# Scratch rows in memory by chunk and partition, sample queries times states as rounded halves, and two output buffers for the sample states

## The chip, the cores and the metric

One core of a Trainium2 chip (trn2). The metric is device time of one launch in microseconds; the median of three runs counts.

## The reference

One inference step of a two-layer decoder, with the same weights for a prompt (1 sequence of 1024 tokens) and for samples (8 sequences of 8 tokens, with stored states). All data are float32 and D = 1024.

- Layer 1, retention: h = RMSNorm(x); h @ w_in (1024 x 6144) gives q, k (4 heads of 256), v and a gate (4 heads of 512); q and k are rotated by position (rope). Per head S_t = g S_{t-1} + k_t^T v_t and o_t = q_t S_t, computed by chunks of 128 tokens for the prompt. For a sample sequence b the part of its stored state is `cross = (q_b @ S_b) * g^(t+1)`, and the new state is g^8 S_b + k^T v. Then o is normed, gated with silu, multiplied by w_out (2048 x 1024) and added to x.
- Layer 2, a Mamba-2 mixer: in-projection, a convolution over four tokens, a chunked recurrence over 32 heads, norm by groups, out-projection, added. A last RMSNorm ends it.

Outputs are both groups' y, the new states and the last rows before the convolution.

## The kernel before, in words

Six stages follow each other: projection of layer 1 (`phase_heads`, the "head" of the run in the first 100 us), retention (`phase_retention`), its output stage (`phase_mix`, p2), projection, convolution and recurrence of layer 2 (`phase_ssd`), and its output stage (`phase_mix`, p4). Between them rows pass through scratch tensors in HBM: `ret_proj` (6144 x 1088), `g1T` and `g2T` (2048 x 1088), all stored feature by feature with 1088 tokens (1024 of the prompt, 64 of the samples) in a row. A load of one chunk of 128 tokens thus reads 512 bytes per feature.

Most products run on rounded halves: an operand x is rounded to the type float32r (hi), and lo = x - hi is rounded too; hi*hi + hi*lo + lo*hi replaces one product in full float32. ScalarE rounds, VectorE subtracts.

`phase_heads` (line 99) works through 24 pairs of 128-column tiles of w_in with Strassen's scheme of seven products (Winograd's form: `ORDER`, `SPLIT`), 168 matmuls of 272 columns a pair (line 246). Ahead of it, ten tiles of tokens are loaded, normed (line 452), turned on TensorE (line 261) and split into the seven operands of x: `first_half` for tiles 0 to 4, `second_half`, `high_sums` and `low_sums` for tiles 5 to 9; GpSimd makes one of the operands, S4 (lines 415, 418). Pair 0 runs between and behind these tiles (`first_pair`). VectorE combines the seven products of each pair (lines 495 to 527), rotates the first eight pairs (`rope`, lines 538 to 546, six operations a half) and prepares the next pair's weights (lines 428 to 433 and 444). In every engine the order is written out by hand, and engines meet by semaphores: in the second pair TensorE waits ahead of its second product for the sum that line 527 makes for the pair before. SP stores finished tiles, two per pair, from two buffers, and loads the weights of pair u + 2.

`phase_retention` (line 625) loops over 4 heads and 8 chunks. For a chunk c TensorE turns v and k of the next chunk (lines 821, 828), makes the state's increment (line 885), sums of squares (line 848), y (lines 897, 900), the next chunk's scores (line 835), and then the sample part `sample(h, c)` for sequence c (the one of c = 0 comes in the pass of c = 1):

```
for k in ks:
    cols = qm_cols[:, at:min(at + P, NK * DB * NS)]
    nc.tensor.matmul(cr_ps[0:cols.shape[1], :], cols, s_in[:, s, k, :], ...)
```

`qm` holds the sample queries spread with zeros, so that sequence c adds only into its own 8 rows of `cr_ps` (line 860). The new state's increment follows in halves (lines 866, 867). ScalarE copies v and k by tokens (`prepare`, lines 941, 943), masks the sample keys (line 963), squares y (line 969), takes the sums (line 975) and issues the store of the sample state. VectorE adds states (line 1096 for samples, into one buffer, after the store before has ended; line 1113 for the prompt), gates y (line 1090) and decays scores (line 1084). GpSimd spreads `qm` (lines 1060, 1063), decays queries (line 1045) and adds squares. SP's queue in the pass of chunk c: the state of c + 1 (line 747), four loads of chunk c + 4 (line 718), the store of the gated chunk (line 754), the sums (line 758), and at c = 2 five loads of the next head's samples (line 730). In the last head SP also loads w_out, and ScalarE and VectorE split it (lines 2256, 2262).

`phase_mix` (line 2270) loads `g1T` or `g2T` in four parts a chunk (line 2314), scales, splits and multiplies (line 2372).

## Time and profile before

| | us |
|---|---|
| median of three runs | 2268.73 (2264.75 to 2270.7) |
| the profiled execution | 2267.79 |
| its span, first to last instruction | 2266.0 |
| TensorE busy | 2089.3 |
| VectorE busy | 1270.8 |
| ScalarE busy | 856.6 |
| GpSimd busy | 384.2 |
| mean granted TensorE clock | 0.964 of full speed |

In the profile PE is TensorE (PEld its weight loads), DVE VectorE, ACT ScalarE, POOL GpSimd; SPq and ACTq are the queues that issue DMAs. Busy times of engines run side by side, so they don't add up to the span. A row of the timeline shows the start, the duration, the engine, the line and the tiles written and read; matmuls overlap, so what one costs is the distance of the starts in an unbroken series. In brackets stands the idle time ahead of an instruction and what ended it.

### The profile page before, as it was taken

What the parts mean: (1) busy time and instruction counts of PE and PEld (TensorE: products, weight loads), DVE (VectorE), ACT (ScalarE), POOL (GpSimd) and SP (SyncE); (2) the same over time, 40 slices, a digit from 0 to 9 for tenths busy, and PEclk for the clock granted to TensorE, in tenths of its full rate; (3) what the DMA queues carried; (4) which work ended last, traced back from release to release, by engine and by line L of the source; (5) the groups of instructions that cost most, each with busy time, mean ns of one, the idle gap of its engine ahead of it and who ended that gap; (6) DMA issues with size and microseconds to landing.
All of it is one profiled execution on the core that took longest, in us unless ns stands there. A gap on an engine that the chain in (4) does not pass through costs nothing. (4 is left out here: it accounts for less than half of the span.)

```text
span 2266.0 us, 42099 instructions
## 1 busy us (share of the span) xinstructions
PE 2089.3 (92%) x14126; PEld 1897.3 (84%) x14126; DVE 1270.8 (56%) x1912; ACT 856.6 (38%) x1905; POOL 384.2 (17%) x572
## 2 busy tenths in 40 slices
PE   3999999999699997999698999999999999957998
PEld 3999999999467665888498999999999999855886
DVE  7899655666234346323144767685757676663331
ACT  6212212322222234323144545454545445463331
POOL 1000000000122211000001434242433334320000
PEclk8899999999899998999899999999999999988999
DMA  4133233231788798344332333333333332365340
GB/s 146 62 110 111 101 114 96 97 105 68 214 243 253 238 275 293 103 113 131 87 103 61 78 86 90 80 85 79 96 85 82 84 99 76 77 194 155 109 126 28
DMA packets 423239, 273.95 MB, mean 121 GB/s; under 512 B 116433, under 2 KB 389041, under 8 KB 423017
## 3 DMA queue, kind: packets, MB, share of 16 engines
q1 hardware_dynamic: 374902, 242.77, 37.2%
q10 hardware_dynamic: 48144, 28.76, 4.2%
q8 instruction: 102, 1.67, 0.3%
q14 instruction: 91, 0.75, 0.1%
HBM read 184.59 MB, written 86.88 MB: 120 GB/s over the span
## 5 line engine op out<-in xcount | busy, mean ns | idle before, releaser
L1438 PE MATMUL p3acc_ps<-xn2hi,p3whi 128*128 128x272 f32 x1536 | 462.9, 301 | 20.5 <-DVE xn2lo L2152 14.3
L1438 PE MATMUL p3acc_ps<-xn2lo,p3whi 128*128 128x272 f32 x1536 | 447.1, 291 | 0.0
L1438 PE MATMUL p3acc_ps<-xn2hi,p3wlo 128*128 128x272 f32 x1536 | 447.0, 291 | 0.0
L246 PE MATMUL p1ps<-x1hi,w1hi 128*128 128x272 f32 x1344 | 391.3, 291 | 4.2 <-DVE y1out L527 4.2
L246 PE MATMUL p1ps<-x1hi,w1lo 128*128 128x272 f32 x1344 | 390.5, 291 | 0.0
L246 PE MATMUL p1ps<-x1lo,w1hi 128*128 128x272 f32 x1344 | 389.5, 290 | 0.0
L1438 PEld LDWEIGHTS p3acc_ps<-xn2hi,p3whi 128*128 128x128 f32 x1536 | 293.8, 191 | 21.8 <-DVE xn2lo L2152 14.4
L1438 PEld LDWEIGHTS p3acc_ps<-xn2lo,p3whi 128*128 128x128 f32 x1536 | 294.1, 191 | 0.2
L1438 PEld LDWEIGHTS p3acc_ps<-xn2hi,p3wlo 128*128 128x128 f32 x1536 | 293.5, 191 | 0.0
L246 PEld LDWEIGHTS p1ps<-x1hi,w1hi 128*128 128x128 f32 x1344 | 255.8, 190 | 4.4 <-issue 4.4
L246 PEld LDWEIGHTS p1ps<-x1hi,w1lo 128*128 128x128 f32 x1344 | 255.9, 190 | 0.0
L246 PEld LDWEIGHTS p1ps<-x1lo,w1hi 128*128 128x128 f32 x1344 | 255.8, 190 | 0.0
L2023 DVE SCALAR_TENSOR_TENSOR p3zb<-p3mid,params,p3zb 128x1112 f32<-128x1112 f32 x96 | 138.1, 1439 | 31.6 <-ACT p3zb L1651 18.8
L1916 POOL TENSOR_TENSOR s_gn<-s_yd,p3zb 128x256 f32<-128x256 f32 (+1 forms) x72 | 67.3, 935 | 319.8 <-DVE s_yd L2096 299.0
L364 ACT ACTIVATE y1sums<-p1ps 128x544 f32<-128x544 f32 x24 | 15.0, 625 | 273.1 <-PE p1ps L246 273.1
L2372 PE MATMUL p2acc<-w2hi,p2ghi 128*128 128x512 f32 (+1 forms) x288 | 92.2, 401 | 10.4 <-DVE p2glo L2466 10.4
L2372 PE MATMUL p4acc<-w4hi,p4ghi 128*128 128x512 f32 (+1 forms) x288 | 90.1, 395 | 12.3 <-DVE p4glo L2466 12.3
L1639 ACT ACTIVATE p3mid<-p3acc_ps 128x272 f32<-128x272 f32 x96 | 38.1, 397 | 144.7 <-PE p3acc_ps L1438 144.3
L2372 PE MATMUL p2acc<-w2lo,p2ghi 128*128 128x512 f32 (+1 forms) x288 | 91.3, 398 | 0.0
L2372 PE MATMUL p2acc<-w2hi,p2glo 128*128 128x512 f32 (+1 forms) x288 | 91.3, 398 | 0.0
L2372 PE MATMUL p4acc<-w4hi,p4glo 128*128 128x512 f32 (+1 forms) x288 | 89.8, 393 | 0.0
L2372 PE MATMUL p4acc<-w4lo,p4ghi 128*128 128x512 f32 (+1 forms) x288 | 89.5, 392 | 0.0
(287 smaller groups left out, 4053.6 us busy)
## 6 DMA issues: line engine op xcount, KB each, us to landing
ret_proj<-y1out SPq DMA_DIRECT2D x48, 544.0 KB, 2.7
w1raw<-in_ret_w_in SPq DMA_DIRECT2D x48, 512.0 KB, 5.0
p3raw<-in_ssm_w_in SPq DMA_DIRECT2D x48, 512.0 KB, 4.4
r_vg<-ret_proj SPq DMA_DIRECT2D x64, 256.0 KB, 3.6
r_sin<-in_state_ret SPq DMA_DIRECT2D x32, 512.0 KB, 5.9
out_ret_sample<-r_sout ACTq DMA_DIRECT2D x32, 512.0 KB, 6.0
s_cr<-sums SPq DMA_DIRECT2D x64, 256.0 KB, 3.3
r_qk<-ret_proj SPq DMA_DIRECT2D x64, 128.0 KB, 2.4
```

Of the source, the lines that this page charges most:

```text
L246: last = nc.tensor.matmul(bank[:, 2 * at + i, 0:HB], w[s][:, idx, k, :], x[:, idx, k, i * HB:(i + 1) * HB], start=(k == 0 and j == 0), sto ...
L364: nc.scalar.activation(s1, slot(0), ACT.Copy).then_inc(s1_done, 1)
L1438: last = nc.tensor.matmul(pr_ps[:, n % 2, 0:TB], wt[:, j % 2, k, :], x[:, k, b * TB:(b + 1) * TB], start=(k == 0 and i == 0), stop=(k == K ...
L1639: last = nc.scalar.activation(mid[:, j % 2, TAP - 1 + b * TB:TAP - 1 + (b + 1) * TB], src, ACT.Copy)
L1916: nc.gpsimd.tensor_tensor(gn[:, slot(c), :, 0:width(c)], yd[:, :, 0:width(c)], zb[par][:, ZS:NT6, cols(c)], ALU.mult).then_inc(q["gated"], 1)
L2023: nc.vector.scalar_tensor_tensor(zb[par][:, j, 0:PW], mid[:, j % 2, w:w + PW], params[:, bass.ds(channel(G, j), 1), w], zb[par][:, j, 0:PW ...
L2372: last = nc.tensor.matmul(acc[0:r, t % 2, cols], x[:, t % 2, k, 0:r], wt[:, k, cols], start=(k == 0 and j == 0), stop=(k == KI - 1 and j = ...
```

## The change

- Scratch tensors: `ret_proj` becomes `ret_qk` (per head and chunk, partition, 2 rows, 128 tokens) and `ret_vg` (v and gate together), with tensors of their own for the samples; `g1T` and `g2T` become (chunk, partition, 16 rows, 128 tokens). A chunk of q or k is 1 KB in one piece per partition, v and gate 4 KB, a gated chunk 2 KB (1 KB in layer 2). A chunk of retention is loaded with three DMAs; the projection stores a tile with two, in pieces of 512 bytes.
- Sample queries times states: ScalarE rounds the state (`state_high`) and the queries (`queries_high`), VectorE and GpSimd make the low halves; `qm` holds high halves in rows 0 to 63 and low halves in 64 to 127 of a sequence's 128 columns, and four float32r products per sequence replace two float32 products. `s_hi` and `s_lo` lie in the room of the last two blocks of `whi`. The two halves of `cr_ps` are added in the product with `pairs` (two identities on top of each other).
- Sample states out: two buffers with a semaphore each.
- The head of `phase_heads`: pair 0 is computed as 8 plain units of 24 matmuls (2 tiles by 4 blocks of 272 tokens), beginning once three tiles are there; ScalarE copies their results out. The operands S1 to S4 of x are made for whole blocks of 272 tokens behind the tile loop, and pair 1 is the first in Strassen's scheme, with an order of its own. Pair 0's two ropes and pair 1's first one stand in VectorE's list for pair 1 (`second_pair`), ahead of the line-527 sum of pair 1.

The core of the diff:

```diff
-    XB, TP = 4, 3
+    XB, TP = 3, 3
-    ORDER_0 = (0, 2, 5, 1, 4, 3, 6)
+    ORDER_1 = (0, 2, 5, 3, 1, 4, 6)
...
-                        sp.dma_start(out[bass.ds((2 * u + j) * P, P), :], C[s][:, j, :]).then_inc(stored[s], 16)
+                        if kind == "rope":
+                            chunks, rows = (x[bass.ds(u, 1), ..., j, :] for x in qk_out)
+                        else:
+                            at = (0 if kind == "copy" else 4) + 2 * s + j
+                            chunks, rows = (x[bass.ds(v - kinds.index(kind) // 2, 1), ..., at, :] for x in vg_out)
+                        sp.dma_start(chunks.rearrange("o c p t -> p (o c) t"),
+                                     C[s][:, j, 0:SEQ].rearrange("p (c t) -> p c t", t=P)).then_inc(stored[s], 16)
+                        sp.dma_start(rows.rearrange("o p t -> p (o t)"), C[s][:, j, SEQ:T]).then_inc(stored[s], 16)
...
+                def unit(b, j):
+                    n, h, i = 2 * b + j, b // 2, b % 2
+                    pe.wait_ge(w_low, j + 1)
+                    pe.wait_ge(x22 if h else xa, NH if i else HB // P + 1)
+                    if n >= 2:
+                        pe.wait_ge(taken, n - 1)
...
+                    for t in range(4):
+                        turn(t)
+                    unit(0, 0)
+                    turn(4)
+                    unit(0, 1)
+                    turn(5)
+                    turn(6)
+                    unit(1, 0)
+                    turn(7)
+                    unit(1, 1)
+                    turn(8)
+                    turn(9)
+                    for b in range(2, 4):
+                        for j in range(2):
+                            unit(b, j)
...
             def _(pool):
+                pool.wait_ge(s2_raw, NT - NH)
+                pool.wait_ge(mm, 7)
+                for i in range(2):
+                    at = slice(i * HB, (i + 1) * HB)
+                    nc.gpsimd.tensor_tensor(xr[:, S4, :, at], rawA[:, 1, :, at], xr[:, S2, :, at], ALU.subtract).then_inc(s4_raw, 1)
...
+                def second_pair():
+                    take_c11(1, 0, 1, 2)
+                    low_sum(S1, 0, xs1, 5)
+                    low_sum(S1, 1, xs1, 6)
+                    add_weights(2, 0)
+                    low(2, 0, SPLIT[0:3])
+                    take_u2(1, 5, 0)
+                    take_u3(1, 5, 1)
+                    take_u4(1, 6, 2)
+                    take_c22(1, 1, 6, 2)
+                    take_c21(1, 1, 3, 3)
+                    low(2, 0, SPLIT[3:7])
                     dma_wait(dve, tables_in, 2)
-                    dve.wait_ge(s4_raw, NT - NH)
                     rope(0, 0, 1)
+                    rope(0, 0, 0)
+                    rope(1, 1, 1)
...
+                add_weights(1, 1)
+                low(1, 1, SPLIT)
+                add_first(0)
+                add_first(1)
+                low_sum(S3, 0, xs3, 1)
+                low_sum(S3, 1, xs3, 2)
...
+                    for dst, src in ((qk[:, c % SL, 0:NK, :], one(qk_in[0], h)), (qk[:, c % SL, NK:2 * NK, :], one(qk_in[0], RH + h)),
+                                     (vg[:, c % SL, :, :], one(vg_in[0], h))):
+                        sp.dma_start(dst, src[c]).then_inc(q[f"in{c % SL}"], 16)
...
-                    pe.wait_ge(q[f"sin{s}"], 16 * (4 * h + c // 2 + 1) + B)
-                    ks = range(NK) if c < NCH - 1 else range(NK)[::-1]
+                    pe.wait_ge(q["s_lo"], 8 * h + c + 1 + B)
+                    for k in range(NK):
+                        for part in (s_hi, s_lo):
+                            last = nc.tensor.matmul(cr_ps[:, :], qm[:, k, c * P:(c + 1) * P], part[:, k, :],
+                                                    start=(c == 0 and k == 0 and part is s_hi),
+                                                    stop=(c == NCH - 1 and k == NK - 1 and part is s_lo))
+                    last.then_inc(q["cr_mm"], 1)
...
+                def state_high(h, c):
+                    act.wait_ge(q[f"sin{c % 2}"], 16 * (4 * h + c // 2 + 1) + B)
+                    act.wait_ge(q["cr_mm"], 8 * h + c + B)
+                    nc.scalar.activation(s_hi, s_in[:, c % 2, :, :], ACT.Copy).then_inc(q["s_hi"], 1)
...
                             prepare(*after(h, c))
                         if c:
+                            state_high(h, c)
                             take_sums(h, c - 1, P)
...
                             samples_by_tokens(h)
+                            queries_high(h)
+                            state_high(h, 0)
...
-                    dve.wait_ge(q["stored"], 16 * (8 * h + c) + B)
-                    nc.vector.scalar_tensor_tensor(s_out[:, :, :], s_in[:, s, :, :], rcol[:, bass.ds(h, 1), 3],
+                    dve.wait_ge(q[f"stored{s}"], 16 * (4 * h + c // 2) + B)
+                    nc.vector.scalar_tensor_tensor(s_out[:, s, :, :], s_in[:, s, :, :], rcol[:, bass.ds(h, 1), 3],
...
+                def state_low(h, c):
+                    dve.wait_ge(q["s_hi"], 8 * h + c + 1 + B)
+                    nc.vector.tensor_tensor(s_lo, s_in[:, c % 2, :, :], s_hi, ALU.subtract).then_inc(q["s_lo"], 1)
...
                             sample_state(h, c - 1)
+                            state_low(h, c)
...
-                    sp.dma_start(gr[:, t % 2, ks(i), 0:rows[t]], g_v[:, ks(i), t * P:t * P + rows[t]]
+                    sp.dma_start(gr[:, t % 2, ks(i), 0:rows[t]], (g_dram[0][t] if t < NCH else g_dram[1])[:, ks(i), :]
```

## Rows read from the trace of the kernel before

**Rows 1.** The page's list of engines: busy us, share of the span, instructions
```profile
PE 2089.3 (92%) x14126; PEld 1897.3 (84%) x14126; DVE 1270.8 (56%) x1912; ACT 856.6 (38%) x1905; POOL 384.2 (17%) x572
```

**Rows 2.** List of waits of TensorE: who waited for whom, us in total, times, longest
```profile
PE p1ps L261 <- DVE x1in L452: 36.7, 9, 8.3
...
PE r_vps L821 <- DMA r_vg<-ret_proj: 15.5, 1, 15.5
```

**Rows 3.** Windows: busy us of each engine, granted clock (PEclk), DMA share, GB/s
```profile
100.00:200.00 100.00, 100.00 (x797) 100.00 (x796) 92.23 (x141) 21.90 (x40) 0.00 (x0) 1.00 0.29 98
666.00:740.00 74.00, 70.62 (x395) 51.37 (x394) 28.58 (x36) 20.53 (x47) 15.06 (x29) 0.98 0.81 241
```

**Rows 4.** Timeline, VectorE, first pairs of the head: start us, us, operation
```profile
82.99 0.72 DVE L527 TENSOR_TENSOR y1out<-p1ps,y1sums 128x544 f32<-128x544 f32 x1
...
106.44 0.72 DVE L527 TENSOR_TENSOR y1out<-p1ps,y1sums 128x544 f32<-128x544 f32 x1
...
127.58 0.72 DVE L527 TENSOR_TENSOR y1out<-p1ps,y1sums 128x544 f32<-128x544 f32 x1
```

**Rows 5.** Timeline, TensorE, one chunk of a retention head
```profile
698.54 0.61 PE L835 MATMUL r_misc<-r_qk 128*128 128x128 f32 x4
698.99 1.88 PE L860 MATMUL r_cr<-r_sin,r_qm 128*128 128x512 f32 x4
...
700.94 0.40 PE L867 MATMUL r_sb<-r_vlo,r_ktm 128*128 128x512 f32 x1
701.17 0.40 PE L866 MATMUL r_sb<-r_vhi,r_ktm 128*128 128x512 f32 x1
...
702.07 0.38 PE L828 MATMUL r_misc<-r_ident,r_qk 128*128 128x128 f32 x2
...
706.91 0.61 PE L835 MATMUL r_misc<-r_qk 128*128 128x128 f32 x4
```

**Rows 6.** Timeline, VectorE and then SP, around the same chunk
```profile
700.60 0.28 DVE L1084 TENSOR_TENSOR r_sc<-r_misc,r_dec 128x128 f32<-128x128 f32 x1
...
696.46 0.40 SPq L730 DMA_DIRECT2D r_qs<-ret_proj  x1
...
700.25 0.37 SPq L747 DMA_DIRECT2D r_sin<-in_state_ret  x1
...
712.87 0.40 SPq L747 DMA_DIRECT2D r_sin<-in_state_ret  x1
```

**Rows 7.** Groups by line: ScalarE, then VectorE: busy us, mean ns, idle before
```profile
L2256 ACT ACTIVATE w2hi<-w2raw,hn 128x1024 fp32r<-128x1024 f32 x14 | 15.6, 1145 | 7.2 <-DMA w2raw<-in_ret_w_out 7.1
...
L457 DVE TENSOR_TENSOR x1lo<-x1first,x1hi 128x1024 fp32r<-128x1024 f32 x4 | 4.9, 1223 | 2.1 <-ACT x1hi L350 2.1
```

**Rows 8.** Timeline, ScalarE, VectorE and TensorE, samples at the start of a head
```profile
670.86 0.47 ACT L958 ACTIVATE r_kts<-r_misc,r_col 128x256 fp32r<-128x256 f32 x1
...
673.07 0.42 DVE L1124 TENSOR_TENSOR r_kts<-r_vs_ktf,r_kts 64x256 fp32r<-64x256 f32 x1
...
673.19 3.23 PE L860 MATMUL r_cr<-r_sin,r_qm 128*128 128x512 f32 x4
675.83 0.83 PE L866 MATMUL r_sb<-r_vhi,r_ktm 128*128 128x512 f32 x1
```

**Rows 9.** The tile of the incoming sample states: landing of its loads
```profile
DMA to landing us min/median/max: 4.0/5.9/9.8
```

**Rows 10.** DMA queues from 580 to 900 us: packets, MB, share of 16 engines
```profile
q1 hardware_dynamic: 95642, 62.91, 69.4%
q10 hardware_dynamic: 9792, 18.88, 15.6%
```

**Rows 11.** Timeline, tile work of the head: ScalarE (two rows), VectorE
```profile
12.13 1.06 ACT L340 ACTIVATE y1cos<-x1in 128x1024 f32<-128x1024 f32 x1
...
15.56 1.06 ACT L340 ACTIVATE y1cos<-x1in 128x1024 f32<-128x1024 f32 x1
...
56.52 1.77 DVE L471 TENSOR_TENSOR x1raw<-x1raw,x1first 128x512 f32<-128x512 f32 x1
```

More of the change, by code:

```diff
@@ L263, in turn @@
                     last.then_inc(turned, 1)
[L265 to L274 removed]
+                def unit(b, j):
[4 more added lines that the diff above has]
+                        pe.wait_ge(taken, n - 1)
+                    for kk in range(KD):
+                        half, k = kk // KH, kk % KH
+                        idx = (A21, A22)[half] if h else (A11, A12)[half]
+                        for p, (w, x) in enumerate(((first_hi, xh), (first_hi, xl), (first_lo, xh))):
+                            last = nc.tensor.matmul(bank[:, n % 2, 0:HB], w[:, 2 * j + half, k, :],
+                                                    x[:, idx, k, i * HB:(i + 1) * HB],
+                                                    start=(kk == 0 and p == 0), stop=(kk == KD - 1 and p == 2))
+                    last.then_inc(units, 1)
```

383 lines of the change are left out of this document (202 added, 181 removed).

## The prediction

> **What bounds the kernel now.** The page's list of engines comes first: TensorE is busy 92% of the span, VectorE 56% [rows 1]. So time is gained where TensorE waits or where its own work shrinks. The list of its waits shows where it waits [rows 2]: 36.7 us for the normed tiles of the head, and 15.5 us between projection and retention for the first rows to land. The windows show the two stages that the change touches [rows 3]: from 100 to 200 us TensorE issues 797 matmuls with no gap (125.5 ns each), but VectorE is 92% busy beside it; in a retention head TensorE is 95% busy and the DMA engines 81%.
>
> Two close looks follow. **Head.** VectorE paces TensorE there: the sums of line 527, which free the PSUM place that the next pair's second product needs, start for pairs 0, 1 and 2 at 82.99, 106.44 and 127.58 [rows 4]. The first step, 23.45 us, has a TensorE that had waited; the second, 21.14 us, is the pair's own work (168 matmuls by 125.5 ns are 21.1). With VectorE 92% busy, later rope pairs cannot make up lost time, and they lose none either; so the head's effect can be read off where this sum of pair 2 starts. **Retention.** A chunk's y ends where the next scores (L835) begin, 698.54 and 706.91: 8.37 us a chunk, and TensorE has no gap in it [rows 5]. The queries-times-states line (L860) begins at 698.99; the next products (L866, L867) are spaced 0.23 (700.94, 701.17), and since the second of them starts at 700.94 the first really began at 700.71. So L860, recorded as four passes, holds TensorE 1.72 us a chunk, 0.43 a pass.
>
> **Part 1, sample queries.** The two full-precision products (four passes of 0.43) become four products of rounded halves, the form of L866 and L867, 0.23 each: 0.93 us for 1.72, 0.79 less. Is TensorE still what ends last? Count from the end of y, 698.54. VectorE finishes the decayed scores at 700.88 [rows 6]; the key transposes (L828) that need them come at 702.07 now [rows 5] and at 701.28 then: 0.4 us remain. Added on ScalarE: one rounding of 1024 columns, about 1.1 us (L2256, the nearest row, takes 1.15 [rows 7]), behind the key copy, so done near 703.5. Added on VectorE: a subtraction of 1024 columns, 1.22 us (L457 [rows 7]), done near 704.8. The products ask for it after y and scores, near 706.5, so both are hidden; uncovered they would cost 2.3 us a chunk. Nothing else waits behind them: on VectorE the state sum stands next, and it needs y's end. So 7 chunks by 4 heads by 0.79 are 22.1 us.
>
> The first chunk's sample (c = 0) gains nothing. ScalarE rounds the keys from 670.86, then two small query roundings (0.6 us) and the state, to about 673.0; VectorE finishes line 1124 at 673.5 and then subtracts until 674.7, where L860 began at 673.19; L866, held by the masked keys until 675.83 [rows 8], now comes at 675.8 to 676.5. I take 0.3 us lost, with four heads about 1. GpSimd's low query halves wait for ScalarE's, with its squares queued behind them; TensorE asks for those only after the next st products, several us later: 0.
>
> States are needed earlier, by a rounding and a subtraction. SP issues a state load (L747) 5.96 us after y's end (706.91 to 712.87 [rows 5, 6]), behind the chunk's loads; these are three now instead of four, 0.5 us less: 5.4. With a period of 7.57 the load must have landed 7.5 us later. Loads take 4.0/5.9/9.8 us (min/median/max [rows 9]), so the median fits. In chunk 2 of three heads SP has five sample loads ahead of it (696.46 to 700.25 [rows 6]), 3.8 us, and the state comes about 2 us late, less what shorter landings give back: I take 2 us in all, bounds 0 and 8. The second out buffer takes away line 1096's wait for the store; VectorE is not what ends last there: 0. Sum for retention: -22.1 + 1 + 2 = -19. Bounds: -25 if c = 0 gains its 0.79 too, -12 with the late loads and 2 us lost at c = 0.
>
> **Part 2, rows by chunk and partition.** In the retention stage SP's transfers cost 69.4% of 16 engines over 320 us for 95,642 packets: 37 ns for 658 bytes on average; ScalarE's queue, nearly all rows of 2 KB, 15.6% for 9,792: 82 ns [rows 10]. Per KB that is 56 against 43 ns. A chunk moves 2,048 packets of 512 B (q, k, v, gates, result) and 512 of 2 KB (state in and out): (2048 x 37 + 512 x 82)/16 = 7.4 us, in 8.37. With pieces of 1, 4 and 2 KB I price its first megabyte as 512 packets of 82 ns: 5.2 us in all, in 7.58. So the layout moves no wait of TensorE in a steady chunk by itself, but it keeps the transfers from becoming the bound after part 1. The Trainium skill, "DMA: Bandwidth & Descriptors", Specifications, puts the smallest transfer for full rate at 512 B; by that the old pieces would be as good as the new ones, and the chunk would keep its 7.4 us. The rows speak against it (56 and 43 ns per KB); what would follow is rival 2. The head's stores go out in pieces of 512 B, 2,304 a pair (5.3 us of 16 engines at 37 ns each, in 21) where DMA is 29% busy [rows 3], from two buffers: 0. At the entry of retention three loads replace four: 1 of the 15.5 us. At the start of each output stage the first scaling waits for its loads, now in rows of 2 KB (four of 256 KB, 13 ns a KB less over 16 engines: 0.8 us); I take 0.5 us each. Sum -2, bounds 0 and -4.
>
> **Part 3, the head** (line 99 on). Pair 0 is now 8 plain units, 192 matmuls for 168: +3.0 us of TensorE, hidden while VectorE paces it. VectorE's list: ten norms by 1.2 (1024 columns, as L457), first-half copies and subtractions 8, first weights 2.4, second-half tiles 11, together 33 us from about 7; about 7 us of waiting for ScalarE, whose tiles follow each other by 3.4 us at first (12.13 to 15.56 [rows 11]) and hardly faster with three copies of 512 columns for two of 1024: tile work ends near 47.7. Then pair 1's weights (11 operations of 512 columns) 6.9, the first sum 2.5, four low halves 4.9. GpSimd's two subtractions of 1088 columns fall here, and VectorE stands while GpSimd runs: line 471, 512 columns, takes 1.77 beside one of 512, where half of L457's 1.22 would do [rows 7, 11]. So 512 columns cost 1.16, and 1088 cost 2.5; two are 5.0: 67.0, less some overlap 66.3. Low halves of S1, the first sum and one more GpSimd subtraction: 72. Pair 2's weight sums and three lows 4.4, five sums 3.2, four lows 2.5: 82.1. Three ropes by 4.2 (six operations of 0.72 [rows 4], less overlap): 94.8, where pair 1's line-527 sum starts. TensorE, idle some 11 us by then, restarts as it did before; the next sum comes 23.45 later: 118.2 against 127.58, 9.4 us earlier. Bounds: without GpSimd in the way pair 1's products pace it instead, about 91 (-13); with 5 us more of waiting or twice the stand beside GpSimd, 100 (-4).
>
> **Sum**: -19 - 2 - 9.4 = -30.4 from the profiled execution's 2267.79 us (2266.0 of span; 0.9 under the median 2268.73): 2237 us.
>
> **Rivals.** (1) The forecast, 2226 to 2252. (2) Retention gives its gain back: transfers at the old price fill 7.4 of 7.57 us, states land late and the chunk stays near 8.37. For it: DMA already 81% busy [rows 3]; against: 56 and 43 ns per KB. Only head and entries remain: 2267.8 - 11.4 = 2256. By the page "DMA: Bandwidth & Descriptors" of the Trainium skill this would be the course. (3) The head gains nothing, since VectorE holds it and three ropes stand ahead of the sum: if pair 1's sum starts at 104 or later, 2267.8 - 21 = 2247. For it: 92% busy; against: seven sums of pair 0, 0.72 each, leave VectorE. (4) Slower: state loads. If they land after L us, two periods must hold 5.4 (issue) + L + 2.65 (splitting) - 0.45 (scores), so a period is (L + 7.6)/2: 8.37 at L = 9.1; from L = 10.0 it eats the other gains too. At L = 11 it is 9.3: 28 x 0.93 - 11.4 = +15, so 2282. For it: a maximum of 9.8; against: the median 5.9. (5) The layout changes nothing anywhere: 2239, inside the forecast's range.
>
> **Numbers.** Chances: forecast with (5) 0.66, (2) 0.15, (3) 0.13, (4) 0.04, a mixture of (2) and (4) that ends near no change 0.02. A measurement of this kernel tells about 0.3%, 6.8 us. So faster 0.94, same 0.02, slower 0.04. Range: the bounds add to -25 - 4 - 13 = -42 and -12 - 0 - 4 = -16; with 2 us of the runs' own spread below, and up to (2) and (3) above, 2224 to 2257.
>
> **What would show it.** Right: the line-860 products spaced 0.23, a chunk of 7.6 us, state loads landed before their rounding, DMA near 70% in a head, TensorE idle some 11 us before the second product of pair 2. Wrong: chunks still near 8.4 with a wait for a state load or a low half; pair 1's line-527 sum past 104 us; long waits of VectorE in the tile work of the head.

## The result, and the profile after

The changed kernel takes 2262.6 us (median of 20 runs, 2257.9 to 2272.8), the kernel before, run beside it, 2266.4 us (20 runs, 2263.4 to 2270.7). The ratio is 0.9983, 95% interval 0.9976 to 0.9989: 3.9 us gained, 2.5 to 5.4. The prediction had 2237 us and a range of 2224 to 2257, so some 26 us of the forecast gain are missing. The profiled execution of the changed kernel took 2264.74 us (span 2262.9); the one before, 2267.79 (2266.0). So 3.1 us of span are to be traced through the stages.

First the list of engines and the waits of TensorE of the changed kernel (they answer to [rows 1, 2]).

```profile
PE 2079.0 (92%) x14150; PEld 1907.8 (84%) x14150; DVE 1305.5 (58%) x1927; ACT 888.5 (39%) x1945; POOL 392.9 (17%) x558
```

```profile
PE p1ps L272 <- DVE x1in L510: 17.8, 6, 8.9
...
PE r_vps L913 <- DMA r_vg<-ret_vg: 14.6, 1, 14.6
...
PE p1ps L257 <- DVE y1out L592: 10.2, 1, 10.2
...
PE r_cr L949 <- DVE w2hi L1205: 9.1, 6, 2.3
```

TensorE's busy time fell by 10 us. The wait for normed tiles halved, a wait of 10.2 us in pair 2 was foretold (about 11), and there is a new one: the sample product (L949) waits six times for the low half of a state (the tile w2hi, in whose place the halves lie), 2.35, 2.21, 2.14 and 1.79 us in the first chunks of the four heads and 0.33 us in chunk 4 of heads 1 and 2.

**Head.** The timeline of VectorE, then of GpSimd, answers to [rows 4]; line 592 is the old line 527.

```profile
57.93 2.48 DVE L548 TENSOR_TENSOR x1lo<-x1raw,x1hi 128x1088 fp32r<-128x1088 f32 x2
62.90 4.74 DVE L548 TENSOR_TENSOR x1lo<-x1raw,x1hi 128x1088 fp32r<-128x1088 f32 x2 [2.49 <-issue]
...
68.20 6.55 DVE L548 TENSOR_TENSOR x1lo<-x1raw,x1hi 128x1088 fp32r<-128x1088 f32 x2
...
98.10 0.72 DVE L592 TENSOR_TENSOR y1out<-p1ps,y1sums 128x544 f32<-128x544 f32 x1
...
120.79 0.72 DVE L592 TENSOR_TENSOR y1out<-p1ps,y1sums 128x544 f32<-128x544 f32 x1
```

```profile
58.23 7.06 POOL L473 TENSOR_TENSOR x1raw<-x1first,x1raw 128x1088 f32<-128x1088 f32 x2 [57.77 <-PEq L310]
67.31 6.30 POOL L477 TENSOR_TENSOR x1lo<-x1raw,x1hi 128x1088 fp32r<-128x1088 f32 x2 [2.02 <-ACT x1hi L403]
```

Pair 2's sum starts 6.8 us earlier than before (120.79 for 127.58). A pair of low halves that begins ahead of GpSimd's work takes 2.48 us; the two pairs that fall beside it take 4.74 and 6.55 us, and between them and the first VectorE stands 2.49 us, by the code for GpSimd's first subtraction.

**Retention.** One steady chunk on TensorE, answering to [rows 5]:

```profile
604.30 0.61 PE L927 MATMUL r_misc<-r_qk 128*128 128x128 f32 x4
604.67 1.18 PE L949 MATMUL r_cr<-w2hi,r_qm 128*128 128x512 f32 x4
605.68 0.39 PE L957 MATMUL r_sb<-r_vhi,r_ktm 128*128 128x512 f32 x1
...
611.88 0.61 PE L927 MATMUL r_misc<-r_qk 128*128 128x128 f32 x4
```

The chunk is 7.58 us for 8.37, as predicted. But the stage as a whole, from the first state products to the last squares, took 303.9 us (583.29 to 887.22) where it had taken 301.3 (590.19 to 891.52). The table says where: the distances between the starts of the state products (L976, before L885), read off the two timelines of TensorE, in us.

| part of the retention | before | after | difference | predicted |
|---|---|---|---|---|
| first chunks of the four heads | 12.20, 12.58, 12.61, 10.56 | 15.53, 16.04, 15.53, 13.97 | +13.1 | +1 |
| chunks 1 to 6, heads 0 to 2 | 50.2 each | 46.35, 48.19, 46.94 | -9.1 | -12.2 |
| last chunks, heads 0 to 2 | 12.01, 12.20, 12.10 | 13.09, 11.89, 11.70 | +0.4 | -2.4 |
| last head from chunk 1 to its last squares | 66.5 | 64.7 | -1.8 | -5.5 |
| sum | 301.3 | 303.9 | +2.6 | -19 |

The first chunk of head 1, which before stood in [rows 8]: TensorE, then ScalarE, then VectorE.

```profile
658.26 3.62 PE L976 MATMUL r_st<-r_v,r_kt 128*128 128x512 f32 x4
...
665.15 0.41 PE L920 MATMUL r_misc<-r_ident,r_kks 128*128 128x128 f32 x2 [1.16 <-DVE r_sc L1188]
667.03 0.42 PE L927 MATMUL r_misc<-r_qs,r_kks 128*64 128x64 f32 x4 [1.47 <-ACT r_kts L1050]
...
670.72 2.07 PE L949 MATMUL r_cr<-w2hi,r_qm 128*128 128x512 f32 x4 [2.21 <-DVE w2hi L1205]
672.60 0.63 PE L957 MATMUL r_sb<-r_vhi,r_ktm 128*128 128x512 f32 x1
673.02 0.63 PE L958 MATMUL r_sb<-r_vlo,r_ktm 128*128 128x512 f32 x1
...
674.30 2.55 PE L976 MATMUL r_st<-r_v,r_kt 128*128 128x512 f32 x4
```

```profile
666.92 1.04 ACT L1055 ACTIVATE w2hi<-r_sin 128x1024 fp32r<-128x1024 f32 x1
```

```profile
668.44 0.84 DVE L1233 TENSOR_TENSOR r_kts<-r_vs_ktf,r_kts 64x256 fp32r<-64x256 f32 x1
669.30 1.36 DVE L1205 TENSOR_TENSOR w2hi<-r_sin,w2hi 128x1024 fp32r<-128x1024 f32 x1
```

TensorE has turned the next keys at 668.5 and then stands until VectorE's low half ends at 670.66 (the two VectorE rows ran beside GpSimd; L1233 took 0.84 us for the 0.42 of [rows 8]). And then everything is slow: the sample products hold TensorE 1.88 us, where it is 1.01 in the steady chunk (604.67 to 605.68), masked-key products start 0.43 apart instead of 0.23, and state products take 2.55 us for 1.88. The windows of the same stretch say why (the column after POOL is the granted clock):

```profile
654.50:662.00 7.50, 7.50 (x25) 5.07 (x23) 0.43 (x1) 1.60 (x4) 1.50 (x3) 0.54 0.93 330
662.00:669.00 7.00, 3.81 (x29) 2.88 (x29) 3.49 (x6) 4.06 (x9) 1.79 (x3) 0.99 0.37 108
669.00:676.00 7.00, 5.28 (x11) 3.64 (x12) 2.96 (x4) 2.81 (x5) 2.19 (x2) 0.53 0.12 45
676.00:697.00 21.00, 21.00 (x136) 17.43 (x136) 12.21 (x14) 7.72 (x15) 5.03 (x9) 1.00 0.73 232
```

The granted clock falls to the lower level (0.5, 1.2 GHz) twice at the start of this head: at about 655, behind the sample sums of the head before, and at about 669, in the third of its waits. From the sample scores (667.03) to the next state products (674.30) it is 7.27 us, and in heads 0, 2 and 3 7.27, 7.28 and 7.19. Before it had been 3.85, 5.52, 5.61 and 3.87: in heads 1 and 2 the lower clock had already been paid there (L860 at 3.23, [rows 8]), in heads 0 and 3 not. So 10.2 of the 13.1 us stand in this stretch. The rest, 2.9 us, is the first state product of heads 1 and 2, 3.62 and 3.23 us for 1.98, where the clock had fallen at the end of the head before.

The sample sums themselves, at the end of head 1; first the changed kernel, then the kernel before at the same place:

```profile
730.62 0.41 PE L1011 MATMUL r_y<-r_pairs,r_crs 128*128 128x64 f32 x2 [0.69 <-ACT r_crs L1114]
730.96 0.43 PE L1008 MATMUL r_y<-r_scs,r_vs_ktf 64*128 64x64 f32 x2
```

```profile
736.64 0.40 PE L920 MATMUL r_y<-r_ident,r_crs 64*128 64x64 f32 x2 [0.67 <-ACT r_crs L1007]
736.88 0.38 PE L917 MATMUL r_y<-r_scs,r_vs_ktf 64*128 64x64 f32 x2
```

Products over 128 rows (the high and low queries' sums) now alternate with products over 64 rows, 0.34 to 0.37 us apart where eight products over 64 rows had stood 0.22 to 0.24 apart.

Chunk 4 of head 1, finally, took 9.56 us. SP's timeline, then ScalarE's, then TensorE's:

```profile
693.15 0.37 SPq L821 DMA_DIRECT2D r_qs<-ret_qks  x1
...
697.39 0.37 SPq L839 DMA_DIRECT2D r_sin<-in_state_ret  x1
```

```profile
702.32 1.06 ACT L1055 ACTIVATE w2hi<-r_sin 128x1024 fp32r<-128x1024 f32 x1 [3.62 <-DMA r_sin<-in_state_ret]
```

```profile
703.68 0.68 PE L927 MATMUL r_misc<-r_qk 128*128 128x128 f32 x4 [1.14 <-ACT r_ssr L1079]
```

That is the late load behind the five sample loads which the prediction had: it cost 2.0 us in head 1, 1.0 in head 2 and nothing in head 0, 3.0 for the 2 predicted. TensorE felt it first ahead of the next scores, 1.14 us, since ScalarE takes the sums of squares (L1079) only behind the state's rounding in its list. The low half itself came 0.33 us late.

### The profile page after: what moved, and what is told of

Read it like the earlier page. It is cut to its first block and busy times, and to the rows that moved or that the text cites. A ratio compares the mean times of both kernels' runs of the same rounds, so it can differ in the third digit from the quotient of the medians.

```text
span 2262.9 us, 42151 instructions
## 1 busy us (share of the span) xinstructions
PE 2079.0 (92%) x14150; PEld 1907.8 (84%) x14150; DVE 1305.5 (58%) x1927; ACT 888.5 (39%) x1945; POOL 392.9 (17%) x558
## 5 line engine op out<-in xcount | busy, mean ns | idle before, releaser
L257 PE MATMUL p1ps<-x1hi,w1hi 128*128 128x272 f32 x1288 | 373.8, 290 | 14.8 <-DVE y1out L592 10.2
L257 PE MATMUL p1ps<-x1hi,w1lo 128*128 128x272 f32 x1288 | 373.3, 290 | 0.0
L257 PE MATMUL p1ps<-x1lo,w1hi 128*128 128x272 f32 x1288 | 372.4, 289 | 0.0
L257 PEld LDWEIGHTS p1ps<-x1hi,w1hi 128*128 128x128 f32 x1288 | 244.0, 189 | 15.4 <-issue 15.4
L257 PEld LDWEIGHTS p1ps<-x1hi,w1lo 128*128 128x128 f32 x1288 | 244.4, 190 | 0.0
L257 PEld LDWEIGHTS p1ps<-x1lo,w1hi 128*128 128x128 f32 x1288 | 244.1, 189 | 0.0
L2134 DVE SCALAR_TENSOR_TENSOR p3zb<-p3mid,params,p3zb 128x1112 f32<-128x1112 f32 x96 | 137.9, 1437 | 31.2 <-ACT p3zb L1762 18.5
```

Source lines behind the costliest of these rows:

```text
L257: last = nc.tensor.matmul(bank[:, 2 * at + i, 0:HB], w[s][:, idx, k, :], x[:, idx, k, i * HB:(i + 1) * HB], start=(k == 0 and j == 0), sto ...
L2134: nc.vector.scalar_tensor_tensor(zb[par][:, j, 0:PW], mid[:, j % 2, w:w + PW], params[:, bass.ds(channel(G, j), 1), w], zb[par][:, j, 0:PW ...
```

## The experiments

Differences are to the kernel before, 2266.4 us, run beside each on the same chip (5 rounds; 20 runs of the change, 4 to 12 of each other kernel): (ratio - 1) x 2266.4. Two kernels of the table are compared through it.

| run | median us | ratio, 95% interval | difference us |
|---|---|---|---|
| the change | 2262.6 | 0.9983, 0.9976 to 0.9989 | -3.9 |
| head_alone | 2260.9 | 0.9977, 0.9968 to 0.9987 | -5.2 |
| whole_product | 2263.6 | 0.9990, 0.9981 to 0.9998 | -2.3 |
| layout_alone | 2264.3 | 0.9995, 0.9986 to 1.0004 | -1.1 |
| one_store | 2266.2 | 0.9996, 0.9986 to 1.0006 | -0.9 |
| early_halves | 2252.5 | 0.9941, 0.9928 to 0.9954 | -13.4 |
| samples_behind | 2263.8 | 0.9982, 0.9969 to 0.9994 | -4.1 |
| after_filled | 2251.7 | 0.9934, 0.9920 to 0.9947 | -15.0 |
| rows128 | 2254.6 | 0.9948, 0.9932 to 0.9964 | -11.8 |
| s4_vector | 2260.5 | 0.9968, 0.9957 to 0.9980 | -7.3 |
| before_filled | 2266.4 | 0.9996, 0.9988 to 1.0005 | -0.9 |
| combined | 2246.8 | 0.9916, 0.9901 to 0.9932 | -19.0 |
| combined_filled | 2239.1 | 0.9883, 0.9866 to 0.9901 | -26.5 |
| filled_old_loads | 2242.7 | 0.9894, 0.9879 to 0.9909 | -24.0 |
| combined_first | 2239.5 | 0.9874, 0.9859 to 0.9889 | -28.6 |

### Parts alone

**head_alone**: the kernel before with the new phase_heads, which stores its rows as before. The edit as a difference to the changed kernel:

```
-def phase_heads(nc, sb, ps, sem, A, qk_out, vg_out):
+def phase_heads(nc, sb, ps, sem, A, out):
...
+                        sp.dma_start(out[bass.ds((2 * u + j) * P, P), :], C[s][:, j, :]).then_inc(stored[s], 16)
```

> The kernel before with the changed projection phase only (rows in the old layout). What the two traces show: pair 2's sum of the first product starts 6.8 us earlier in the changed kernel (120.79 for 127.58). Theory: that gain is the head's own and goes through to the end, so 6 to 7 us under the kernel before. Rival: the stores in pieces by chunk are part of it, or the time is given back at the next stage's loads, which then only wait longer: 0 to 3 us under. The prediction on record had 9.4 here.

5.2 us under (2.9 to 7.3): the first theory within its interval, the prediction's 9.4 outside it. In its profile retention starts 8.1 us earlier (576.93 for 585.02), but only 3.4 us are left at the next stage: head 0 took 1.4 us longer, and the last head, where the weights of the output stage are loaded, 2.8. The profiled execution was the slowest of the nine (2265.3 us), so how much of the gain is given back as a rule stays open.

**layout_alone**: stores and loads by chunk and partition, everything else as before.

```
-                    for dst, src, m in ((qk_dst[:, 0:NK, :], qT, NK), (qk_dst[:, NK:2 * NK, :], kT, NK),
...
+                    for dst, src in ((qk[:, c % SL, 0:NK, :], one(qk_in[0], h)), (qk[:, c % SL, NK:2 * NK, :], one(qk_in[0], RH + h)),
```

> The kernel before with only the rows in memory by chunk and partition (stores of the head, loads of the retention, stores and loads of the gated rows); head, full-precision product and one store buffer as before. The prediction had 2 us less for it, bounds 0 and 4. Theory: less, because the steady chunk (8.37) never waited for transfers; what is gained at the entry (0 to 1 us of the 15.5) is within the noise: 0 to 3 us under the kernel before. Rival: the stores of the head, five to eight times as many pieces, cost something later: 1 to 3 us slower than the kernel before.

1.1 us under, from 3.2 under to 0.9 over: the theory's 0 to 3. The steady chunk stays at 8.37.

**whole_product**: the change without part 1.

```
-                            last = nc.tensor.matmul(cr_ps[:, :], qm[:, k, c * P:(c + 1) * P], part[:, k, :],
+                        nc.tensor.matmul(cr_ps[0:cols.shape[1], :], cols, s_in[:, s, k, :],
```

> The changed kernel with the sample queries' product back in full precision (no rounded halves, no splitting of the states), layout, head and two store buffers as changed. Theory: the halves save 0.79 us in a steady chunk and lose about 3.3 us at each head's first chunk, by a wait for the low half of the first state and the lower TensorE clock behind it, so retention as a whole gains nothing from them: this kernel is 1 to 5 us faster than the changed one, 5 to 9 under the kernel before, its steady chunk 8.37 us, its first chunk 12.2 to 12.6. Rival (the prediction on record): the halves are worth 19 us, this kernel is 15 us slower than the kernel before. Second rival: the first chunk is long for another reason (layout, two buffers): it stays at 15.5 to 16 here, and this kernel is 18 us slower than the kernel before.

First chunks of 12.44, 12.88, 12.63 and 12.68, steady ones of 8.37: so it is the halves that lengthen the first chunk, and neither layout nor buffers (second rival out). The forecast's 15 us slower is out too. In time it is 2.3 us under the kernel before, 1.6 slower than the change, not 1 to 5 faster; the intervals overlap. Rounded halves as built gave next to nothing.

**one_store**: one buffer for the stored sample states.

```
-        s_out = sb(ctx, "r_sout", [P, 2, NK, RDV], F32)
+        s_out = sb(ctx, "r_sout", [P, NK, RDV], F32)
```

> The changed kernel with one buffer for the stored sample states again. In the changed kernel a stored state is ready at 691.0, its store is issued at 692.5 and lands some 6 us later; the next is due at 697.3, so with one buffer VectorE would wait 1 to 2 us in each chunk, and the next state's load, low half and product with it. Theory: the second buffer is needed once the chunk is 7.58 us long; without it steady chunks come to 8 us or more: 5 to 15 us slower than the changed kernel. Rival: the wait lies beside other work, as in the kernel before (25.8 us of it there, none on TensorE's path): within 2 us of the changed kernel.

3 us slower than the change, and the steady chunk still 7.58, so the theory's mechanism is wrong. VectorE does wait more than before, but beside TensorE's work:

```profile
DVE r_sout L1200 <- DMA out_ret_sample<-r_sout: 46.0, 21, 4.3
```

### The first chunk: wait or clock

**early_halves**: the next head's first state is halved at the end of the head before.

```
                                          scale=rcol[:, bass.ds(h, 1), 4]).then_inc(q["cr_ev"], 1)
+                    if more:
+                        state_high(h + 1, 0)
...
                     sample_state(h, NCH - 1)
+                    if more:
+                        state_low(h + 1, 0)
```

> The changed kernel, but the halves of the next head's first state are made at the end of the head before (ScalarE behind the scaling of the sample sums, VectorE behind the last stored state), where both engines stand idle for 2 us and more; the first head keeps the old place. Theory: the wait for the low half (2.1 us) goes in three heads, and with it the low clock behind it; the first chunk falls from 15.5-16.0 to 12 to 13: 8 to 11 us faster than the changed kernel, 12 to 15 under the kernel before. Rival: the clock has already fallen at the end of the head before and stays low whatever the wait, so only about the wait itself comes back, and part of it goes to the next wait: 2 to 6 us faster than the changed kernel.

9.5 us faster than the change. The three waits that could go have gone (three are left, 3.0 us in all: the first head's 2.35 and the two of 0.33 in chunk 4):

```profile
PE r_cr L949 <- DVE w2hi L1208: 3.0, 3, 2.3
```

The first chunks of heads 1 to 3 are now 11.75, 13.65 and 12.45, 7.7 us less in all. The three waits were 6.1 us; more than that came back, which speaks for the clock behind them.

**after_filled**: the waits stay, but TensorE does products that nobody reads while it would wait.

```
+                def fill(n):
+                    nc.tensor.matmul(sb_ps[:, 0, 0:n], ident[:, :], rq[:, :, :].rearrange("p h n -> p (h n)")[:, 0:n], start=True, stop=True)
...
+                    if sample is not None:
+                        held(pe, q["sb_add"], 8 * sample + B, passed)
+                        fill(512)
                     held(pe, q["k_ev"], n + B, passed)
...
+                    if c == 0:
+                        for _ in range(2):
+                            fill(512)
                     pe.wait_ge(q["s_lo"], 8 * h + c + 1 + B)
...
+                            fill(512)
+                            fill(256)
                             scores(prep(h, NCH), n, qs, kks[:, :, 0, :], NS)
```

> The changed kernel with unread products of TensorE in all three waits of a head's first chunk: those of the filled run, and two more of 512 columns (1.7 us) ahead of the wait for the low half of the first state. All waits themselves stay where they are. Theory: part of the 3.3 us lost there is the lower clock behind the waits (sample product 2.07 for 1.18, masked-key products 0.43 for 0.23 apart, next state products 2.55 to 2.74 for 1.88, some 2.5 us a head); with TensorE busy these come back though the waits stay: the first chunk falls from 15.5-16.0 to 13 to 14 and the kernel is 6 to 11 us faster than the changed kernel. Rival: the waits alone are the loss, the low clock only falls into them: 0 to 3 us.

11 us faster than the change, by adding work. Its first chunk of head 1, on TensorE (L910 is the unread product, L958 the sample product), and the two windows that answer to 0.99 and 0.53 above:

```profile
664.35 1.88 PE L910 MATMUL r_sb<-r_rq,r_ident 128*128 128x512 f32 x4
666.72 1.20 PE L958 MATMUL r_cr<-w2hi,r_qm 128*128 128x512 f32 x4 [0.49 <-DVE w2hi L1216]
667.76 0.40 PE L966 MATMUL r_sb<-r_vhi,r_ktm 128*128 128x512 f32 x1
667.99 0.40 PE L967 MATMUL r_sb<-r_vlo,r_ktm 128*128 128x512 f32 x1
...
668.68 1.88 PE L985 MATMUL r_st<-r_v,r_kt 128*128 128x512 f32 x4
```

```profile
662.00:669.00 7.00, 6.26 (x26) 3.59 (x26) 3.02 (x4) 4.75 (x10) 3.98 (x5) 1.00 0.50 149
669.00:676.00 7.00, 7.00 (x46) 5.73 (x44) 4.69 (x6) 1.28 (x4) 1.75 (x3) 1.00 0.46 150
```

VectorE's low half comes as late as before (3.65 us behind the sample scores, 3.63 with the change), yet the products behind it run at the full level (1.0, 2.4 GHz): 0.23 apart, state products 1.88. The first chunks are 13.0, 13.8, 14.23 and 13.51, 6.5 us less in the four. All of it lies between the sample scores and the next state products, 5.61, 5.66, 5.66 and 5.60 us for 7.27, 7.27, 7.28 and 7.19. That stretch can be compared across profiles: in those of one_store, samples_behind and s4_vector, which leave it as in the change, it is 7.24 to 7.28 us in all twelve heads. Chunk 1 behind them is 7.6 in heads 0 to 2 for 8.0 to 8.4, 2 us more. So the clock's fall is a loss of its own beside the wait.

**before_filled**: the same unread products (without the last two) in the kernel before.

> The kernel before with nothing changed but the unread products of TensorE at a head's first chunk, as in the filled run. Theory: the lower clock behind the two waits of the first chunk is paid in the kernel before too (its sample product takes 3.23 us there for 1.98 elsewhere): with TensorE busy through the waits the first chunk falls from 12.2-12.6 to 11 or so: 3 to 6 us under the kernel before. Rival: the kernel before loses little there, and the fill only delays it: no difference or up to 2 us slower.

The rival: 0.9 us under, from 2.7 under to 1.1 over. The first chunks fell to 11.98, 11.09, 11.99 and 11.89 where three had been 12.2 or more, 1 us in all over the four. In heads 1 and 2 the clock was held: from the sample scores to the next state products it is 4.08 us for 5.52 and 5.61. But the first state products of heads 2 and 3 took 2.88 and 3.19 us for 1.98 and 1.88. So holding the clock by unread products paid in the change, with its longer wait, and not here.

### The other losses

**samples_behind**: the sample loads one chunk later, behind the state load.

```
-                        if c == 2 and more:
-                            load_samples(h + 1)
...
+                        if c == 3 and more:
+                            load_samples(h + 1)
```

> The changed kernel with the five loads of the next head's sample rows issued one chunk later, behind that chunk's state load instead of ahead of it. Theory: in heads 1 and 2 chunk 4 waits for a state that was issued 4.9 us late behind these loads (chunk 9.56 and 8.57 us for 7.58); now all chunks from 2 to 6 are 7.58 us: 2 to 3 us faster than the changed kernel. Rival: the five loads delay the next transfers in the same way wherever they stand, so a later chunk waits instead: no difference.

No difference to the change (4.1 and 3.9 us under): the rival's number, but not its mechanism. Its twelve runs lie between 2252.9 and 2268.0 us. No later chunk of heads 0 to 2 waits; chunks 2 to 6 of heads 0 to 2 are 7.57 to 7.70. In its profile what it gained is given back at the heads' ends and starts: last chunks 13.14, 13.07, 13.01 (with the change 13.09, 11.89, 11.70), the last head's first chunk 15.69 (13.97).

**rows128**: the sample score product over 128 rows, the lower 64 zero.

```
-                        nc.tensor.matmul(y_ps[:, p, 0:NS], vs[:, cols], scs[:, :], start=True, stop=False)
+                        nc.tensor.matmul(y_ps[:, p, 0:NS], vs_ktf[:, cols], scs[:, :], start=True, stop=False)
```

> The changed kernel with the sample score product of each head's end over 128 rows (the lower 64 zero) instead of 64, so that it alternates with no product of another height. Theory: in the changed kernel products over 64 and over 128 rows alternate there, eight pairs 0.36 us apart, where the kernel before had eight over 64 rows 0.22 us apart: 0.8 to 1.1 us a head. Now they stand 0.22 to 0.25 apart and the last chunk of a head is some 1 us shorter: 3 to 4 us faster than the changed kernel. Rival: the 0.36 come from the 128 rows of the scaled sums alone: no step is shorter, no gain.

```profile
726.80 0.41 PE L1011 MATMUL r_y<-r_pairs,r_crs 128*128 128x64 f32 x2 [0.82 <-ACT r_crs L1114]
727.04 0.39 PE L1008 MATMUL r_y<-r_scs,r_vs_ktf 128*128 128x64 f32 x2
```

The starts are 0.22 to 0.24 us apart, and it is 8 us faster than the change (intervals 8.2 to 15.4 and 2.5 to 5.4 under the kernel before), nearly twice what the spacing gives (4.5). Last chunks are 11.06, 10.86, 10.86, and the first chunks, which the edit doesn't touch, 14.80, 14.28, 14.89 and 13.96, 3.1 us less: in this profile the clock doesn't fall at the heads' ends (the first state products of heads 1 and 2 take 1.98 us, with the change 3.62 and 3.23). Whether the even spacing did that stays open: in the profile of s4_vector, which leaves the heads' ends as in the change, they take 1.98 and 2.76. The Trainium skill, "TensorEngine Tiling (Array Packing)", Key Properties, has it that a change of tiling mode drains TensorE; the 0.36 against 0.22 us agree.

**s4_vector**: the head's S4 operations on VectorE.

```
-                    nc.gpsimd.tensor_tensor(xr[:, S4, :, at], rawA[:, 1, :, at], xr[:, S2, :, at], ALU.subtract).then_inc(s4_raw, 1)
+                    nc.vector.tensor_tensor(xr[block(S4, i)], rawA[block(1, i)], xr[block(S2, i)], ALU.subtract).then_inc(s4_raw, 1)
```

> The changed kernel with the four S4 operations of 1088 columns of the second pair's operand (two subtractions, two low halves) on VectorE in place of GpSimd. Theory: VectorE's four low halves took 2.37 and 3.27 us each instead of 1.24 because they ran beside GpSimd; with GpSimd idle they take 1.24 each, VectorE takes over 5.0 us of work but loses 2.5 us of waiting and 6.3 us of standing, so pair 1's sum of the first product starts 2 to 3.5 us earlier than 98.10, and so does pair 2's (120.79). At the end 1 to 3 us faster than the changed kernel. Rival: those rows are long because of the transfers or TensorE beside them: they stay near 2.4 and 3.3 and pair 1's sum comes 4 to 5 us later.

```profile
62.14 2.48 DVE L540 TENSOR_TENSOR x1lo<-x1raw,x1hi 128x1088 fp32r<-128x1088 f32 x2
...
94.43 0.72 DVE L584 TENSOR_TENSOR y1out<-p1ps,y1sums 128x544 f32<-128x544 f32 x1
...
118.38 0.72 DVE L584 TENSOR_TENSOR y1out<-p1ps,y1sums 128x544 f32<-128x544 f32 x1
```

With GpSimd idle the low halves take 1.24 us each (a row is a pair), and the two sums start at 94.43 and 118.38, 3.7 and 2.4 us earlier than with the change. In time 3.4 us faster; the intervals overlap a little (4.5 to 9.7 and 2.5 to 5.4 under). The Trainium skill, "SBUF — State Buffer", Who interferes with whom, says that a VectorE instruction with two inputs in SBUF and a GpSimd instruction that reads SBUF exclude each other; 3.27 us for 1.24 agree.

### Together

**combined**: early_halves, samples_behind, s4_vector and rows128 in one kernel.

> The changed kernel with four edits together: halves of the next head's first state at the end of the head before, the sample rows' loads behind the next chunk's state load, the S4 operations on VectorE, and the sample score product over 128 rows. If the losses found in the changed kernel are the prediction's missing 20 us and add up: chunks 1 to 6 of all heads at 7.6 us, first chunks of heads 1 to 3 near 12 us, last chunks near 11.3, and in all 16 to 20 us faster than the changed kernel, near 2244. Rival: the lower clock at the heads' ends comes back however few waits there are (as behind the moved sample loads, which took away 3 us of waiting and gained nothing): 11 to 14 us faster, near 2250.

15 us faster than the change (11.5 to 18.5 by its own interval), between the two. Single gains (9.5, 0, 3.4 and 8) add to 21, but by the ends of their intervals to anything from 9 to 33, so whether they add is not shown. First chunks 12.87, 11.98, 11.58 behind head 0, last ones 11.63, 11.17, 10.86.

**combined_filled**: that kernel with unread products ahead of its first two waits.

> The kernel of the run before with products that nobody reads, issued by TensorE at a head's first chunk ahead of its waits for the decayed scores and for the sample keys: one of 512 and then one of 512 and one of 256 columns in full precision, 0.86 and 1.3 us at the full clock, where it waits 1.2 and 1.5 us. Theory: the clock falls because of these waits; with TensorE busy through them it stays at full level, the products behind them run at 0.23 spacing, and the first chunk is 1 to 2 us shorter in each head: 3 to 6 us faster than the run before. Rival: the clock falls for another reason, so the fill changes nothing or, run at half the clock, takes 1 us more per head: 0 to 4 us slower than the run before.

7.5 us faster than combined (the intervals, 22.4 to 30.4 and 15.4 to 22.4 under, touch), and near the time that had been predicted for the change, which is no support for the forecast: it is another kernel. The windows around the starts of heads 1 to 3, combined and then filled:

```profile
655.00:675.00 20.00, 16.77 (x87) 12.68 (x86) 8.53 (x12) 8.15 (x18) 5.58 (x11) 0.86 0.62 209
725.00:745.00 20.00, 16.72 (x92) 13.07 (x92) 9.89 (x14) 8.45 (x20) 6.39 (x11) 0.91 0.65 212
795.00:815.00 20.00, 17.18 (x100) 13.77 (x99) 11.72 (x14) 11.21 (x22) 4.85 (x8) 0.91 0.90 271
```

```profile
655.00:675.00 20.00, 17.91 (x98) 13.62 (x98) 10.52 (x13) 7.80 (x17) 4.83 (x8) 0.91 0.58 162
725.00:745.00 20.00, 17.08 (x100) 12.86 (x101) 10.62 (x13) 7.37 (x16) 4.90 (x8) 1.00 0.57 163
795.00:815.00 20.00, 19.43 (x116) 14.94 (x116) 13.40 (x15) 10.76 (x20) 6.43 (x11) 1.00 0.91 273
```

The filled kernel's heads start 3.7 to 4.9 us earlier, so these windows lie a little later in them; over the 12 us from each head's first state product the clock is 0.78, 0.86 and 0.86, and filled 0.86, 1.00 and 1.00. The clock is held in two of the three. In the two profiles, 6.6 us apart, retention itself differs by 2.7 us only (285.9 and 283.2 between first state products and last squares). Of the rest 1.6 lie ahead of it and 2.2 behind it, where the code is the same; what makes them stays open.

**filled_old_loads**: the filled kernel with the sample loads in their old place.

> The filled kernel with the sample rows' loads back in their old place, ahead of the next state's load. Theory: with the clock held up, the late state costs what it shows, 2 us in the middle heads (chunk 4 at 9.4 for 7.58) and little elsewhere: 3 to 5 us slower than the filled kernel, 21 to 24 under the kernel before. Rival: as in the changed kernel, where moving these loads gained nothing, the wait in chunk 4 is given back at the end of the head: within 1 us of the filled kernel.

2.5 us slower than the filled kernel; the intervals overlap (20.6 to 27.4 and 22.4 to 30.4 under), so whether a late load costs anything by itself stays open. In the profile chunk 4 takes 9.20 and 8.21 us in heads 1 and 2, as expected.

**combined_first**: two edits at retention's start, the identity sum ahead of VectorE's first scores and the first head's state halved before its keys.

```
+                nc.vector.tensor_tensor(pairs[:, :], ident[:, 0:NS], ident[:, NS:P], ALU.add).then_inc(paired, 1)
                 decay_scores(prep(0, 0), 0, sc[:, 0, :], 0, P)
-                nc.vector.tensor_tensor(pairs[:, :], ident[:, 0:NS], ident[:, NS:P], ALU.add).then_inc(paired, 1)
```

> The filled kernel with two edits at the start of retention: the small sum of two identity halves ahead of VectorE's first scores, so that TensorE's second turn does not wait for it (0.9 us), and the first head's first state halved before the sample keys and values instead of behind them (the wait for its low half is 2.35 us). Theory: 1.5 to 3 us faster than the filled kernel. Rival: the masked keys, now later by the subtraction, hold the next products instead: 0 to 1 us faster.

2 us by the ratio, within the uncertainty (medians 2239.5 and 2239.1). In the profiles the first head's first chunk went from 13.72 to 12.04, but the last head's, which the edits don't touch, from 10.78 to 13.89. These two kernels beat both the change and the kernel before, by 23 to 29 us.

## Why the prediction was wrong, by its own steps

**The step that failed: "the first chunk's sample (c = 0) gains nothing", 0.3 us lost a head, 1 us in all (bound: 2).** Measured: 13.1 us in the first chunks, 10.2 of it from the sample scores to the next state products. The prediction had the right chain of work, ScalarE's rounding and then VectorE's subtraction behind the low keys: the low half was due 1.5 us after the product asks for it, and that was taken as covered, since the masked keys would hold the next products until 675.8 in any case. But 675.8 was not the masked keys' doing. In the kernel before ScalarE had them ready at 674.53:

```profile
673.62 0.91 ACT L963 ACTIVATE r_ktm<-r_kts,r_seqcol 128x256 fp32r<-128x256 f32 x2 [2.29 <-DVE r_kts L1124]
```

L860 itself filled the time: from 673.19 to 675.83 the granted clock was 0.50, and it held TensorE 2.64 us for the 1.72 of a steady chunk [rows 5, 8]. The head chosen for the sum was one of the two that had already lost their clock; in heads 0 and 3, 3.85 us stood where 5.52 stood here, and the wait would have been seen bare. The low half came late besides: 3.63 us behind the sample scores, where the prediction had 3.0 (674.7 less 671.67), since VectorE worked beside GpSimd. So the wait (1.8 to 2.35 us) was paid in all four heads, and the clock's fall behind it, not priced at all, in all four too: after_filled gives 6.5 us for it in the first chunks.

**Steady chunks, 0.79 us each: right.** 7.58 us, products 0.23 apart, no late half but the 0.33 us in the two chunks with late loads. **Late loads, 2 us (bounds 0, 8): near**, 3.0 us in two heads; but taking them away (samples_behind, 1.4 to 7.0 under) gained nothing measurable, so what they cost in time is not shown.

**Last chunk of a head, counted as one more chunk at -0.79: missed.** The sums over pairs on 128 rows alternate with products over 64 rows; 0.14 us eight times is 1.1 us a head, and rows128 gains 8 us, part of it elsewhere. The diff showed it: the operand of line 1011 grew from 64 to 128 rows beside an unchanged neighbour. **Last head, -5.5: -1.8 measured.** While weights are loaded, TensorE waits by the profile for ScalarE's copies of the keys, 1.04 and 3.05 us (before 1.06, 0.30 and 2.09). Behind the 3.05 us the granted clock was 0.75 (859.2 to 866 us), behind the 2.09 before 1.00: that chunk took 12.53 us for 10.74, 2.6 us off the forecast. The last chunk, with its sample sums, is 0.9 us longer instead of 0.8 shorter. By the profile ScalarE stood 3.17 us for a load of w_out there (2.81 before), and the keys' copies stand behind the weights in its list; an edit against it was not tried.

**Entry of retention, 1 us of the 15.5: right** (14.6), but 1.0 us goes again at once, since the small identity sum stands behind VectorE's first scores and TensorE's second turn waits for it: a part of the edit that the prediction didn't cost.

**Layout, -2 (bounds 0, -4): the sign, not shown.** Alone it is worth 1.1 us, +0.9 to -3.2. The price per KB was the weaker step: in the changed retention SP's queue moves 1,556 bytes a packet in 79 ns, 51 ns per KB, where [rows 10] had 56; the gain expected from long pieces (43) came only in part.

```profile
q1 hardware_dynamic: 38590, 60.04, 61.8%
```

The 512 B rule that the prediction cited from the Trainium skill, "DMA: Bandwidth & Descriptors", Specifications, is borne out better than the price set against it: with pieces mostly of 512 B a KB cost a tenth more (56 against 51 ns), where the price had 56 against 43. Rival (2), though, which was built on it, did not happen as a mechanism: the chunk is 7.58, not 8.37. Its time, 2256, comes nearer the result than the forecast's, for another cause.

**Head, -9.4 (bounds -13, -4): -6.8 in the trace.** Tile work ended where foretold (48.4 for 47.7), and TensorE stood before pair 2's second product as foretold. The mis-sized term is VectorE's stand beside GpSimd: 72 us forecast for the end of the S1 halves, 74.7 measured; without GpSimd the sums start at 94.43 and 118.38, where the prediction had 94.8 and 118.2. That they agree so closely is partly luck, since VectorE does GpSimd's four operations there as well.

**Two store buffers, 0: perhaps not quite.** one_store is 3 us slower than the change, though the intervals overlap a little (+1.4 to -3.2, and -2.5 to -5.4), so a small worth is likely and not shown.

**Rival (4), late states:** in no steady chunk but the two behind the sample loads did TensorE wait for a state (landing 3.7/5.7/9.7 us, as in [rows 9]).

The sum of the profiles then is: head -6.8, entry -0.1, retention +2.6, the next stage's entry -0.3, the rest +1.5 (1364.9 us from the first output product to the end, 1363.4 before): -3.1, the span's difference.

## What to carry to other kernels

Price the edges of a loop apart from its steady turn: a step that is hidden behind two engines in the middle can be first in line at the start, and what counts is when the waiting instruction could have begun, not when an old trace shows it begin. Where TensorE is the bound, a wait costs itself and then the products behind it if the granted clock falls; read the clock of such stretches before and after, and try unread products in the wait: they paid in the change and not in the kernel before. When an operand changes its number of rows, look at what stands beside it in TensorE's order.

## What the runs showed of the hardware that was not expected

- The granted clock was 0.53 from 669 to 676 us, behind waits of 1.2 and 1.5 us and with one of 2.2 us in it, and 1.00 where the same waits were filled. It fell less where only the first two stood (0.79 from 669 to 677 us in the kernel before).
- Work added made the kernel faster: 11 us by products that nobody reads.
- One profile can mislead by several us in a stage whose clock falls: s4_vector leaves retention's code alone, and its profile has 295.1 us there (581.21 to 876.30) for 303.9 with the change. Its profiled execution took 2254.9 us, the lowest of its eight, which go up to 2262.0. The table by parts above is of one execution; the medians decide.
